# Reordering the attention and GLA stage of the even layer over four engines

### What does this kernel compute?

```python
def _mix_even(h, past_k, past_v, past_ki, s0, w_in, q_norm, k_norm, rel_bias, gate_w2, gate_b2, gla_norm, w_out):
    q, k, v, qi, ki, wi, qb, kb, vb, rb, ab = _split(h @ w_in, EVEN_SIZES)
    ...
    o_a = _dsa_attention(q, k_all, v_all, qi, wi, ki_all, q_pos, k_pos, rel_bias,
                         min(TOPK_MAX, n_keys // 4), min(Q_BLOCK, L))
    log_alpha = jax.nn.log_sigmoid((ab @ gate_w2 + gate_b2).astype(jnp.float32)) / B_GATE_TAU
    o_b, s_new = _gla_chunked(...)
    o_b = _rmsnorm(o_b.astype(h.dtype), gla_norm).reshape(bsz, L, B_VW) * jax.nn.silu(rb)
    out = jnp.concatenate([o_a.reshape(bsz, L, A_W), o_b], axis=-1) @ w_out
```

### What does the change do?

It reorders instructions within the lists of the engines and adapts the waits. On ScalarE the softmax exponentials of chunks 0, 1 and 2 move up between the copies of value and key rows; the high part of the first output weights moves ahead of `turned(3)`; `exps_sample(2)` and `(3)` move ahead of two `heads_high` copies. On VectorE `probs(0)` and `probs(1)` move ahead of `gla_masked`, `heads_out(0)` comes before `heads_out(1)`, `heads_out(4)` before `heads_low(1)`, and the low part of the first output weights leaves it for GpSimd. The tail of the fourth pair of sample heads moves into bank 2 beside that of the third, and both logits wait for both scores. GpSimd scales its gate tiles before it issues the stores, without waiting for the GLA scores.

```diff
--- before.py
+++ after.py
@@ -379,7 +379,7 @@
 
         def sample_tail(e):
 
-            return bank((3, 4, 2, 6)[e])[:, 0:TS]
+            return bank((3, 4, 2, 2)[e])[:, TS * (e // 3):TS * (e // 3 + 1)]
 
 
         def pt_slot(b):
@@ -936,7 +936,7 @@
                         pe.wait_ge(s["g_args"], 1)
                     if b == 3:
                         pe.wait_ge(s["abd_ready"], 1)
-                        pe.wait_ge(s["pv_evac"], 1)
+                        pe.wait_ge(s["pv_evac"], 2)
                     for p in range(A_PAIRS):
                         ins = mm(raw_logit(b)[:, p, :], qbd[:, b, p, :], pr[:, T_K + p, 0:CH * (b + 1)],
                                  start=True, stop=True)
@@ -962,7 +962,7 @@
                     if b == 1:
                         pe.wait_ge(s["abd_ready"], 1)
                     if b in (2, 3):
-                        pe.wait_ge(s["pv_evac"], b)
+                        pe.wait_ge(s["pv_evac"], 2 * b - 3)
                     nk = CH * (b + 1)
                     kts = range((nk + P - 1) // P)
                     for p in range(A_PAIRS):
@@ -979,8 +979,6 @@
                         pe.wait_ge(s["pt_evac"], 3)
                     else:
                         pe.wait_ge(s["ob_ready"], 4)
-                    if e == 3:
-                        pe.wait_ge(s["pt_evac"], 5)
                     mm(bank(sample_banks[e]), qbd[:, 4, p, :], kcT[:, p, :], start=True, stop=True)
                     mm(sample_tail(e), qbd[:, 4, p, :], pr[:, T_K + p, TP:T], start=True, stop=True).then_inc(s["qk_pe"], 1)
 
@@ -1631,19 +1629,19 @@
                     sc.wait_ge(*done)
                     copy(ev_o_hi[:, tiles, cols_], oT[:, tiles, cols_]).then_inc(o_hi, 1)
 
+                exps(0)
                 rows_out("v", vtok, 0, 0)
                 rows_out("v", vtok, 1, 1)
                 rows_out("v", vtok, 2, 2)
+                exps(1)
                 rows_out("k", ktok, 0, 3)
                 rows_out("k", ktok, 1, 4)
                 rows_out("k", ktok, 2, 5)
                 sc.wait_ge(s["vp_pe"], 1)
                 copy(vp, PS[:, 0:1280].rearrange("p (u e) -> p u e", e=P)).then_inc(s["vk_evac"], 1)
+                exps(2)
                 sc.wait_ge(s["kl_pe"], 1)
                 copy(kl_bd, PS[:, 1536:2816].rearrange("p (a c e) -> p a c e", a=2, e=P)).then_inc(s["vk_evac"], 1)
-                exps(0)
-                exps(1)
-                exps(2)
                 turned(0)
                 turned(1)
                 gla_tanh()
@@ -1654,16 +1652,16 @@
                 gla_heads()
                 gla_root()
                 exps_sample(1)
-                turned(3)
                 sc.wait_ge(s["qk_pe"], 4)
                 sc.wait_ge(out_sem, 16 * 8)
                 split_out(DN_EV, 0, ev_wo)
+                turned(3)
                 turned_sample(0)
                 turned_sample(1)
+                exps_sample(2)
+                exps_sample(3)
                 heads_high(slice(4, 8), slice(0, T), (s["ob_ready"], 4))
                 heads_high(slice(0, 4), slice(0, TP), (s["pv_evac"], 4))
-                exps_sample(2)
-                exps_sample(3)
                 turned_sample(2)
                 turned_sample(3)
                 heads_high(slice(0, 4), slice(TP, T), (s["pv_evac"], 5))
@@ -2011,12 +2009,11 @@
                 tt(wab, wab, cols[:, C_MIX + 8:C_MIX + 16].unsqueeze(2).to_broadcast([P, KT, 40]), ALU.mult)\
                     .then_inc(o["odd_open"], 1)
 
-            def split_out(base_dn, m, wo, before, halves_=(0, 1)):
-
-                for half in halves_:
+            def split_out(base_dn, m, wo, before):
+
+                for half in range(2):
                     w = slice(half * 1024, (half + 1) * 1024)
-                    if before + 2 * m + half:
-                        ve.wait_ge(wo_lo, before + 2 * m + half)
+                    ve.wait_ge(wo_lo, before + 2 * m + half)
                     ve.wait_ge(wo_hi, before + 2 * m + half + 1)
                     tt(wo[m % 2][1][:, w], dn[:, (base_dn + m) % 2, w], wo[m % 2][0][:, w].bitcast(F32), ALU.subtract)\
                         .then_inc(wo_lo, 1)
@@ -2222,7 +2219,7 @@
 
                 def logits_sample(e):
                     p = sample_pairs[e]
-                    ve.wait_ge(s["qk_pe"], 5 + e)
+                    ve.wait_ge(s["qk_pe"], (5, 6, 8, 8)[e])
                     ve.wait_ge(s["pt_pe"], 3 if e < 2 else 4)
                     L = logit(4)[:, p, :]
                     ve.wait_ge(s["prepared"], 8 + e)
@@ -2267,14 +2264,14 @@
                 bds(km_bd, T_KB, e_mid_n, 2)
                 ve.wait_ge(s["g_exps"], 3)
                 stt(qm, pr[:, T_QB:T_QB + 2, :], B_K ** -0.5, gdm, ALU.mult, ALU.mult).then_inc(s["bds_ready"], 1)
+                probs(0)
                 bds(qe_bd, T_QB, e_b, 4, B_K ** -0.5).then_inc(s["bds_ready"], 1)
+                probs(1)
                 gla_masked()
-                probs(0)
-                probs(1)
                 probs(2)
                 gla_states()
+                heads_out(0)
                 heads_out(1)
-                heads_out(0)
                 logits(3)
                 logits_sample(0)
                 logits_sample(1)
@@ -2286,15 +2283,13 @@
                 probs_sample(1)
                 gla_gated()
                 heads_out(3)
-                split_out(DN_EV, 0, ev_wo, 0, (0,))
                 logits_sample(2)
                 logits_sample(3)
                 probs_sample(2)
                 probs_sample(3)
-                split_out(DN_EV, 0, ev_wo, 0, (1,))
                 heads_low(0, slice(4, 8), slice(0, T))
+                heads_out(4)
                 heads_low(1, slice(0, 4), slice(0, TP))
-                heads_out(4)
                 heads_low(2, slice(0, 4), slice(TP, T))
                 split_out(DN_EV, 1, ev_wo, 0)
                 residual(DN_EV, ev_wo, 0)
@@ -2686,14 +2681,13 @@
             po.wait_ge(s["k_ready"], 4)
             biased(1)
             biased(2)
+            po.wait_ge(*evacuated(N_EV - 1))
+            po.tensor_tensor(pr[:, T_RB:T_RB + 4, :], pr[:, T_RB:T_RB + 4, :], rstd.unsqueeze(1).to_broadcast([P, 4, T]),
+                             ALU.mult).then_inc(s["prepared"], 1)
             for name, tok in (("v", vtok), ("k", ktok)):
                 po.wait_ge(s[name + "tok_evac"], 3)
                 store(O[f"p_attn_{name}"][0, 0].rearrange("(i p) h d -> p i (h d)", p=P), tok[:, 0:2, :])
                 store(O[f"s_attn_{name}"][0, 0].rearrange("p h d -> p (h d)"), tok[0:TS, 2, :])
-            po.wait_ge(*evacuated(N_EV - 1))
-            po.wait_ge(s["ga_pe"], 1)
-            po.tensor_tensor(pr[:, T_RB:T_RB + 4, :], pr[:, T_RB:T_RB + 4, :], rstd.unsqueeze(1).to_broadcast([P, 4, T]),
-                             ALU.mult).then_inc(s["prepared"], 1)
             po.wait_ge(s["pt_pe"], 2)
             biased(3)
             po.wait_ge(s["prepared"], 7)
@@ -2702,6 +2696,7 @@
             po.wait_ge(s["sg_ready"], 1)
             for name, i in (("p_gla", 4), ("s_gla", 6)):
                 store(O[name][0, 0].rearrange("(a b) d e -> a (b d) e", b=2).rearrange("a q e -> q a e"), Sg(i))
+            split_out(DN_EV, 0, ev_wo, 0)
             squares_of(NORM_FFN[1], X_FFN[1])
 
             po.wait_ge(x_upd, X_FFN[1] + 2)
```

### Where does the old version spend its time?

The page is one execution under the profiler, slowest core; times in us unless marked ns, Lnnn a source line. Parts: engine busy times, 40 slices in busy tenths (PEclk is TensorE's granted clock), DMA queues, the critical chain, the costliest instruction groups (busy, mean ns, idle before and its releaser), DMA issues.

```text
span 1445.3 us, 25204 instructions
## 1 busy us (share of the span) xinstructions
PE 1410.2 (98%) x9678; PEld 1378.1 (95%) x9678; DVE 883.1 (61%) x1395; ACT 590.1 (41%) x986; POOL 362.4 (25%) x343
## 2 busy tenths in 40 slices
PE   7999999999999999999999999999999889999998
PEld 7999999999889999999999999989999789999998
DVE  5666655575877666645666655657564556666632
ACT  6333323435654333323433333557333644333322
POOL 4000024776514000023000012539665332000000
PEclk9999999999999999999999999989999999999999
DMA  7655952434414555953555852222222214555751
GB/s 189 175 151 152 277 152 58 123 114 132 127 59 111 152 145 146 246 148 73 160 147 145 225 161 80 88 88 80 68 88 62 88 59 111 152 145 146 189 160 37
DMA packets 324027, 188.21 MB, mean 130 GB/s; under 512 B 10954, under 2 KB 321352, under 8 KB 323964
## 3 DMA queue, kind: packets, MB, share of 16 engines
q1 hardware_dynamic: 322080, 183.22, 46.1%
q0 software_dynamic: 1216, 3.98, 1.0%
q10 hardware_dynamic: 668, 0.15, 0.1%
HBM read 183.22 MB, written 4.11 MB: 130 GB/s over the span
## 4 chain that ended last, share of the span: by engine, by line
PE 92%; DVE 4%; ACT 2%; issue 1%; DMA 0%; ACTq 0%; DVEq 0%
PE PS L628 21%; PE PS L629 21%; PE PS L630 21%; PE PS L754 2%; PE PS L733 2%; PE PS L756 2%; PE PS L755 2%; PE PS L734 2%; PE PS L735 2%; PE PS L1204 2%; PE PS L1187 2%; PE PS L706 1%; PE PS L708 1%; PE PS L707 1%; PE PS L1215 1%
## 5 line engine op out<-in xcount | busy, mean ns | idle before, releaser
L628 PE MATMUL PS<-h_hi,w_parts 128*128 128x320 f32 x1408 | 437.4, 311 | 5.2 <-issue 2.8
L629 PE MATMUL PS<-h_lo,w_parts 128*128 128x320 f32 x1408 | 435.8, 310 | 0.0
L630 PE MATMUL PS<-h_hi,w_parts 128*128 128x320 f32 x1408 | 435.7, 309 | 0.0
L628 PEld LDWEIGHTS PS<-h_hi,w_parts 128*128 128x128 f32 x1408 | 265.0, 188 | 6.6 <-issue 5.0
L629 PEld LDWEIGHTS PS<-h_lo,w_parts 128*128 128x128 f32 x1408 | 265.0, 188 | 0.3
L630 PEld LDWEIGHTS PS<-h_hi,w_parts 128*128 128x128 f32 x1408 | 265.0, 188 | 0.0
L1350 ACT ACTIVATE w_parts<-gu 128x1024 fp32r<-128x1024 f32 x176 | 176.6, 1050 | 162.3 <-PE PS L630 156.6
L628 PE MATMUL PS<-act_hi,w_parts 128*128 128x320 f32 x704 | 217.7, 309 | 0.0
L630 PE MATMUL PS<-act_hi,w_parts 128*128 128x320 f32 x704 | 217.5, 309 | 0.0
L629 PE MATMUL PS<-act_lo,w_parts 128*128 128x320 f32 x704 | 217.5, 309 | 0.0
L1914 DVE TENSOR_TENSOR w_parts<-gu,w_parts 128x1024 fp32r<-128x1024 f32 x176 | 209.2, 1230 | 4.3 <-ACT w_parts L1350 4.1
(11 more groups left out here) (379 smaller groups left out, 2333.0 us busy)
## 6 DMA issues: line engine op xcount, KB each, us to landing
gu<-in_ffn_w_gate SPq DMA_DIRECT2D x88, 512.0 KB, 4.0
gu<-in_ffn_w_up SPq DMA_DIRECT2D x88, 512.0 KB, 5.2
dn<-in_ffn_w_down SPq DMA_DIRECT2D x32, 1408.0 KB, 7.1
gu<-in_od_w_in SPq DMA_DIRECT2D x32, 512.0 KB, 5.0
gu<-in_ev_w_in SPq DMA_DIRECT2D x26, 512.0 KB, 4.8
dn<-in_ev_w_out SPq DMA_DIRECT2D x4, 1024.0 KB, 5.0
dn<-in_od_w_out SPq DMA_DIRECT2D x4, 1024.0 KB, 5.4
RB<-bias_rows POOLq DMA_DIRECT2D x2, 576.0 KB, 6.3
```

The costliest lines, as they stand in the source:

```text
L628: mm(out, w_hi, hi, start=first, stop=False)
L629: mm(out, w_hi, lo, start=False, stop=False)
L630: return mm(out, w_lo, hi, start=False, stop=last)
```

### What were the times without the change?

| what | value |
|---|---|
| median of 3 executions | 1446.23 us |
| lowest, highest | 1445.87, 1447.0 us |
| profiled execution: its own time | 1447.0 us |
| profiled execution: span | 1445.3 us |
| mean granted TensorE clock | 0.985 of full speed |
| PE busy | 1410.2 us, 98% |
| DVE busy | 883.1 us, 61% |
| ACT busy | 590.1 us, 41% |
| POOL busy | 362.4 us, 25% |
| chain that ended last | PE 92%, DVE 4%, ACT 2%, issue 1% |

### What was predicted before the run?

TensorE was taken to set the time outside the stage, and short hand-offs between ScalarE and VectorE inside it. Terms 1.4 + 1.2 + 1.6 + 0.8 = 5.0 us gave about 1451.2 us; predicted 1451.0 us, range 1447.8 to 1453.5.

### What happened to the run time?

The edit cost 0.75% of the run time.

| | before | changed |
|---|---|---|
| median of 5 executions each | 1446.08 us | 1456.26 us |
| lowest, highest | 1445.0, 1447.0 us | 1455.46, 1461.53 us |
| ratio to before, 95% interval | | 1.0075 (1.0056 to 1.0092) |
| profiled execution: own time, span | 1447.0, 1445.3 us | 1453.42, 1451.7 us |
| mean granted TensorE clock, profiled | 0.985 | 0.986 |

The change costs 10.2 us, 0.7%, twice the 5 us that were forecast. The ratio is the comparison's own estimate; the quotient of the two medians is 1.0070. Seventeen executions of the changed kernel are on record, from 1453.2 to 1461.5 us with a median of 1455.8 us; the three slowest, from 1461.0 us up, had a mean granted clock of 0.980, most others 0.986.

The account below looks back on a forecast made before the run.

Parts of the forecast that it names:

- Early exponentials on ScalarE: Early part of the stage: exponentials of chunks 0 and 1 ahead of the last key row start the GLA scores 1.4 us later.
- Earlier probabilities on VectorE: Early part of the stage: they save nothing, since what follows waits for TensorE's scores and updates.
- Middle: Chunk 3 values and pair 2 logits each about 1 us late, against a 1.23 us low split off VectorE; net +1.2 us.
- The credit for VectorE's split: Middle of the stage: VectorE loses a 1.23 us low split on the chain, counted against the delays there.
- Late: End of stage: two high head copies before the last turns' copies, +1.6 us; second low head part behind last heads, +0.8 us.

### Why was the prediction right in direction and wrong in size?

The forecast was 5 us slower, 1451.0 us, with at most 1453.5; the kernel took 1456.26 us against 1446.08 (ratio 1.0075, interval 1.0056 to 1.0092). "Stage" is the time from the first attention scores to the addition of the second block of the output projection: 58.37 us before, 68.28 us changed.

**The main cause is that a GpSimd instruction can hold a VectorE instruction until it ends, and the change put two pieces of GpSimd's work beside VectorE instructions that TensorE waits for.** The gate scaling, moved ahead of the stores, ran from 369.07 to 372.22 us of the span; a product of the gates on VectorE, 0.45 us long elsewhere in the stage, took 3.18 us and ended 0.34 us after it. The low split of the output weights, moved to GpSimd, ran from 406.04 to 410.91 us; two scalings of the sample probabilities took 1.94 and 2.42 us in place of 0.52 us each. On the chain these are 2.7 and 3.3 us, 6.0 of the 9.9 us by which the stage got longer. With both moves undone and all else left, the kernel took 1450.8 us: about 5.5 of the 10.2 us were gone. With the split alone back on VectorE it took 1453.1 us, with an interval that just overlaps the changed kernel's. With the scaling alone put back it took 1455.4 us, which is not told from the changed kernel. The kernel before with the early scaling alone took 1449.6 us, 3.4 us over its base.

The step that failed is this: the prediction had no term for GpSimd. It took both moves on GpSimd for free and counted the 1.23 us split that left VectorE as a gain. The moves are not worth their full 6.0 us, because ScalarE's waits of 0.9 and 1.0 us lay under the two holds and came out when they were undone. An estimate from these rows, 6.0 - 1.9 us and 1.2 us for the clock (below), gives 5.3 us, close to the 5.5 us measured. Without the two moves the kernel took 1450.8 us, almost the forecast 1451.0 us; in that trace the terms that the prediction did have came to 4.3 of its 5.0 us. That the totals agree so closely is in part luck, as the terms below show.

It could have been read from the trace of before. There the probabilities of chunk 0, 256 elements wide, took 1.40 us and those of chunk 1, 512 wide, 0.69 us:

```profile
380.67 1.40 DVE L2245 TENSOR_TENSOR RB<-RB 128x256 f32<-128x256 f32 x1
...
382.19 0.69 DVE L2245 TENSOR_TENSOR RB<-RB 128x512 f32<-128x512 f32 x1
...
378.88 2.90 POOL L2695 TENSOR_TENSOR RB<-RB 128x1280 f32<-128x1280 f32 x1 [4.83 <-PE PS L902]
```

The slow one ended at 382.07, 0.29 us after the same GpSimd scaling (381.78). A small instruction slower than a larger one on the same line is a mark of being held.

The Trainium skill, page "SBUF — State Buffer", section "Who interferes with whom", states the rule: a VectorE instruction with two SBUF inputs contends with a GpSimd instruction that reads SBUF, and so does one in a 2-port mode, which `tensor_scalar` can enter; the port pair that the two engines share is "an exclusive lock", and beside the 2-port mode the page says that the one that comes second "fully blocks". The trace agrees on both kinds: the held product (3.18 us) has two SBUF inputs, the held scalings (1.94 and 2.42 us) are `tensor_scalar`, and all three began after GpSimd's instruction. The page also says that an instruction with at most one SBUF input, outside the 2-port modes, does not contend, and the trace agrees. In the kernel before, the logits of chunk 3, with one of their inputs in PSUM, ran inside 5.50 us of GpSimd additions and took 1.23 us for 1024 elements, as long as the product of the same size (the probabilities of chunk 3, 1.23 us) with GpSimd idle:

```profile
386.82 5.50 POOL L2701 TENSOR_TENSOR RB<-RB 128x576 f32<-128x576 f32 x4
...
390.36 1.23 DVE L2215 TENSOR_TENSOR RB<-PS,RB 128x1024 f32<-128x1024 f32 x1 [1.26 <-PE PS L941]
...
396.86 1.23 DVE L2245 TENSOR_TENSOR RB<-RB 128x1024 f32<-128x1024 f32 x1
```

**The clock, a second term that was missing.** In the changed kernel TensorE was granted half clock from about 377 to 387 us, before from about 377 to 383.5 us, and the GLA scores took 4.53 us in place of 3.31: 1.2 us. This goes with the early scaling: the traces of all four kernels that had it showed 4.53 us, those of the four without it 2.34 to 3.31 us. How the clock falls differs between executions: with both moves on GpSimd undone, ten executions lay between 1446.5 us (mean granted clock 0.992) and 1454.0 us (0.984).

**Early exponentials on ScalarE, forecast +1.4 us.** The exponentials of chunks 0 and 1 ahead of the last key rows did delay these, and the key turns on TensorE started 2.6 us later into the stage. But their delay lay under the wait for VectorE's held product and added nothing of its own. With both moves on GpSimd undone it showed as 0.9 us. The step was right in kind and too large.

**Earlier probabilities on VectorE, forecast to save nothing.** They saved 0.7 us, because VectorE and not TensorE had held the GLA states; `heads_out(0)` ahead of `heads_out(1)` gave it back, since the scores of chunk 3 now wait for both copies (+0.9 us). The prediction left that second effect out.

**Middle, forecast +1.2 us.** The prediction put 1 us on the weight split ahead of ScalarE's copy of the turned chunk 3 and 1 us on the logits of pair 2 waiting for the scores of pair 3, and took off 1.23 us for the split that left VectorE. These add to 0.8 us, not to the 1.2 us written down; with 0.8 its sum would have been 4.6 us. In the changed kernel the weight split did not reach the chain, since the 3.3 us of held scalings covered it, and the shared wait gave 0.4 us. With both moves on GpSimd undone the values of chunk 3 waited 0.78 us for that copy, the scores of pair 2 came 1.0 us later, and the shared wait added 0.3 us: 1.3 us. So the first 1 us was right and was hidden, and the second was too large. The credit for VectorE's split was worth little, for with the split back on VectorE 1.09 us of idle time were still left behind it.

**Late, forecast +1.6 and +0.8 us.** Measured +1.4 us (the two head copies, 2.20 us, between the last exponentials and the last turned tiles) and +0.7 us (the low part behind the last heads), in the changed kernel and with both moves undone alike. These two terms were right. The 0.6 us of idle time that the first of them took off stands in this row of the kernel before:

```profile
412.55 0.75 ACT L1350 ACTIVATE RA<-PS 128x512 f32<-128x512 f32 x2 [0.58 <-PE PS L997]
```

**What stays open.** With both moves on GpSimd undone 4.6 us are left. The trace shows 4.3 us of waits by the new orders, less 0.5 us that VectorE's order gave back and 1.0 us of better clock, so about 0.8 us of the median is not accounted for. With ScalarE's old order put back as well, the kernel took 1454.5 us, 3.7 us more, with an interval that overlaps; in its trace VectorE waited 1.2 us for exponentials and slipped into GpSimd's scaling (4.49 us for products that take 1.78). So no run separates ScalarE's share from that of VectorE's order. With ScalarE's old order alone put back into the changed kernel, it took 1455.2 us, 1 us less than changed, with the stage 2.7 us shorter: that order is not the main cause. Why the stretches of low clock fall where they do was not tested.

### What carries over to other kernels?

Before moving work to GpSimd or moving it in time, list what VectorE runs in that stretch: an instruction that reads two SBUF operands, or a fast single-source one, can be held until GpSimd's instruction ends, so a 3 us instruction on an idle engine can cost 3 us on the chain. Look in the trace for a VectorE instruction longer than a bigger one of its own line. A wait that looks needless, or a store that stands in front, may be what keeps two engines apart, so judge a reordering by the neighbours that each instruction gets, and not by the length of the lists.

### What was not expected of the hardware?

- Nearly all of a held instruction's work comes after the release. VectorE ended 0.29 us (probabilities of chunk 0, before; 0.43 us long when free) and 0.34 us (product of the gates, changed; 0.45 us when free) after GpSimd's instruction did, and 0.81 us after it where the held one is 0.96 us long when free (probabilities of chunk 2 with both moves undone: 380.13 + 1.92 = 382.05, against 378.35 + 2.89 = 381.24). The profile's spans on GpSimd are rough, so these ends are too.
- GpSimd itself lost little: its scaling took 3.15 us against 2.90 us.
- Removing waits early in the stage can bring a stretch of low clock later. With the gate scaling alone put back, the GLA scores ran at full clock, but from 416 to 428 us the granted clock was 0.57 and the last values took 5.53 us in place of 3.1, and the total fell by less than 1 us. This is one trace of that kernel.
